# Second block's rotary embedding: the partner rows taken by VectorE in blocks of 32 rows

**Profile.** One profiled execution on the slowest core, in us unless ns is written; L12 is line 12 of the kernel. 1 busy time (PEld: TensorE's weight loads), 2 busy tenths in 40 slices (PEclk: granted clock), 3 DMA queues, 4 the chain that ended last, 5 costly groups with the idle time before them and its releaser, 6 DMA issues.

```text
span 1879.4 us, 24353 instructions
## 1 busy us (share of the span) xinstructions
PE 1675.6 (89%) x9332; PEld 1328.9 (71%) x9332; DVE 1080.3 (57%) x2050; ACT 652.0 (35%) x1245; POOL 507.6 (27%) x394
## 2 busy tenths in 40 slices
PE   6689999879899989989899799878999999987888
PEld 4345555437677768856666799878999888776676
DVE  2368788559999993342433588554544454226721
ACT  1313232223333332232323455443444443124401
POOL 0021012014556640012320011015566554013301
PEclk9789999989999999999999899999999999998889
DMA  9122243123444453312122455443344342342231
GB/s 357 45 101 90 101 146 135 67 79 134 171 154 169 178 191 101 101 39 79 66 70 67 142 183 180 161 155 117 135 152 136 113 135 101 101 152 99 68 101 56
DMA packets 63810, 231.69 MB, mean 123 GB/s; under 512 B 7392, under 2 KB 8416, under 8 KB 63312
## 3 DMA queue, kind: packets, MB, share of 16 engines
q1 hardware_dynamic: 61376, 220.75, 34.2%
q0 software_dynamic: 1744, 4.72, 0.8%
q10 hardware_dynamic: 576, 4.68, 0.6%
HBM read 229.08 MB, written 1.05 MB: 122 GB/s over the span
## 4 chain that ended last, share of the span: by engine, by line
PE 68%; DVE 24%; ACT 4%; issue 3%; DMA 1%; POOL 0%; DVEq 0%; SPq 0%; ACTq 0%; POOLq 0%
PE ps L214 17%; DVE junk L306 11%; PE ps L232 6%; PE ps L234 6%; PE ps L233 6%; PE ps L1110 3%; PE ps L1111 3%; PE ps L1112 3%; PE ps L1525 3%; PE ps L678 3%; PE ps L222 2%; PE ps L668 2%; PE ps L571 2%; DVE mod L312 2%; PE ps L276 2%
## 5 line engine op out<-in xcount | busy, mean ns | idle before, releaser
L241 ACT ACTIVATE weights_rounded<-ring 128x1024 fp32r<-128x1024 f32 x196 | 205.4, 1055 | 225.2 <-DMA ring<-in_up 118.2
L232 PE MATMUL ps<-h_hi,weights_rounded 128*128 128x512 f32 (+1 forms) x704 | 243.4, 346 | 41.0 <-POOL weights_rest L253 21.8
L306 DVE CUSTOM_DVE_ANT_0 junk<-ring,cond_rows 128x1024 f32<-128x1024 f32 x160 | 259.9, 1625 | 9.1 <-POOL scratch L962 0.6
L233 PE MATMUL ps<-h_lo,weights_rounded 128*128 128x512 f32 (+1 forms) x704 | 241.0, 342 | 0.0
L234 PE MATMUL ps<-h_hi,weights_rest 128*128 128x512 f32 (+1 forms) x704 | 240.6, 342 | 0.0
L247 DVE TENSOR_TENSOR weights_rest<-ring,weights_rounded 128x1024 fp32r<-128x1024 f32 x130 | 168.2, 1298 | 121.7 <-ACT weights_rounded L241 121.7
L253 POOL TENSOR_TENSOR weights_rest<-ring,weights_rounded 128x1024 fp32r<-128x1024 f32 x66 | 173.3, 2628 | 191.6 <-ACT weights_rounded L241 191.4
L214 PE MATMUL ps<-h,ring 128*128 128x512 f32 (+1 forms) x496 | 196.7, 553 | 10.4 <-DVE h L433 10.4
L232 PEld LDWEIGHTS ps<-h_hi,weights_rounded 128*128 128x128 f32 x704 | 136.4, 194 | 65.8 <-issue 47.3
L214 PEld LDWEIGHTS ps<-h,ring 128*128 128x128 f32 x496 | 94.9, 195 | 104.2 <-issue 95.0
L214 PE MATMUL ps<-mix,ring 128*128 128x256 f32 (+1 forms) x512 | 144.8, 447 | 13.4 <-DVE mix L898 4.7
(11 more groups left out here) (233 smaller groups left out, 3303.2 us busy)
## 6 DMA issues: line engine op xcount, KB each, us to landing
ring<-in_up SPq DMA_DIRECT2D x88, 512.0 KB, 3.5
ring<-in_ada_rest SPq DMA_DIRECT2D x80, 512.0 KB, 3.6
ring<-in_a_in SPq DMA_DIRECT2D x80, 512.0 KB, 3.5
ring<-in_down SPq DMA_DIRECT2D x44, 512.0 KB, 3.5
ring<-in_even SPq DMA_DIRECT2D x20, 512.0 KB, 3.7
ring<-in_ada_first SPq DMA_DIRECT2D x16, 512.0 KB, 10.5
ring<-in_wout SPq DMA_DIRECT2D x16, 512.0 KB, 3.5
ring<-in_odd SPq DMA_DIRECT2D x16, 512.0 KB, 3.5
```

What stands on the lines that cost most here:

```text
L232: te.matmul(bank[:, 0:n], wh[:, k, :], hi(k), start=k == 0, stop=False)
L233: te.matmul(bank[:, 0:n], wh[:, k, :], lo(k), start=False, stop=False)
L241: sc.activation(pair[0], place(*key), ACT.Copy).then_inc(*mark("rounded", *key))
L306: ins = ve.tensor_tensor_reduce(out=JUNK, in0=place("ada", j), in1=CREP[:, c * D:c * D + D], scale=1.0, scalar=0.0, op0=ALU.mult, op1=ALU. ...
```

**Old kernel.**

- median of 3 runs: 1881.57 us (1875.85 to 1883.57)
- profiled execution: its time, its span: 1880.73 us, 1879.4 us
- TensorE matmul busy: 1675.6 us (89%)
- VectorE busy: 1080.3 us (57%)
- ScalarE busy: 652.0 us (35%)
- GpSimd busy: 507.6 us (27%)
- permutation products of this block (L276 on `scratch`): 114 matmul instructions, two for each of 57 tiles, 1280.6 to 1774.9 us of the span
- mean granted TensorE clock: 0.949

**Reference program.**

```python
def apply_rope_2(t, cos, sin):
    half = HEAD_DIM // 2                       # 32
    t1, t2 = tf[..., :half], tf[..., half:]
    return jnp.concatenate([t1 * c - t2 * s, t2 * c + t1 * s], axis=-1)

def mixer_a(x, w_in, w_out, cos, sin):
    # 3 groups (window, stride), 16 heads of 64: q, k turned, v plain
    ...
        q = apply_rope_2(q.reshape(B_, S, A_HEADS_2, HEAD_DIM), cos, sin)
        k = apply_rope_2(k.reshape(B_, S, A_HEADS_2, HEAD_DIM), cos, sin)
        ...  # banded attention of each group
    ...  # groups weighed by their softmax sums
    return (o * jax.nn.silu(z)) @ w_out

def mixer_b(x, w_in, sinks, w_out, cos, sin):
    # 16 query heads, 2 key heads, window 128: q and k turned
    ...
```

**Change tried.** The permutation products of the second block are gone. ScalarE copies each tile into one of two new buffers (`YA`, `YB`); VectorE multiplies that copy by the sines, in four instructions of 32 rows each that write their result to the partner rows; GpSimd multiplies the copy by the cosines into the query or key tile and adds VectorE's result. The sine table carries the sign and is laid out by source row. ScalarE's copy of tile n now waits until tile n-2 has been read by both.

```diff
+    def dve_turn(key, y, tmp, free=()):
+        for e in free:
+            ve.wait_ge(*e)
+        ve.wait_ge(*at("copied", *key))
+        for r in range(0, 128, 32):
+            o = r ^ 32
+            ins = ve.tensor_tensor(tmp[o:o + 32, 0:SEQ], y[r:r + 32, :], CT[r:r + 32, C_SIN2:C_SIN2 + SEQ],
+                                   ALU.mult)
+        ins.then_inc(*mark("rope_sin", *key))
+
+    def pool_turn(key, y, dst, tmp):
+        po.wait_ge(*at("copied", *key))
+        po.tensor_tensor(dst, y, CT[:, C_COS2:C_COS2 + SEQ], ALU.mult).then_inc(*mark("rope_cos", *key))
+        po.wait_ge(*at("rope_cos", *key))
+        po.wait_ge(*at("rope_sin", *key))
+        po.tensor_tensor(dst, dst, tmp[:, 0:SEQ], ALU.add).then_inc(*mark("roped", *key))
...
+    YA = [SCR[:, 3328:3584], SCR[:, 3584:3840]]
...
     def pe_mixer_a(i):
...
-            if n:
-                key, work = a_rope(i, n - 1)
-                if n >= 3:
-                    te.wait_ge(*at("rope_sin", "a", i, n - 3))
-                pe_rope(key, at("copied", *key), QA[n - 1], ROPE2, work)
...
-        pe_values(i, 0, last_rope)
+        pe_values(i, 0)
         te.wait_ge(*at("roped", "a", i, 5))
...
     # act_mixer_a
             round_tile(i, n + 3)
-            act_copy_out(("a", i, n), BANK[6 + n % 2], QA[n])
+            if n >= 2:
+                sc.wait_ge(*at("rope_sin", "a", i, n - 2))
+                sc.wait_ge(*at("rope_cos", "a", i, n - 2))
+            elif i:
+                sc.wait_ge(*at("rope_sin", "a", i - 1, n + 4))
+                sc.wait_ge(*at("rope_cos", "a", i - 1, n + 4))
+            act_copy_out(("a", i, n), BANK[6 + n % 2], YA[n % 2])
...
     # dve_mixer_a
         for n in range(2 * NG):
             dve_rest(("a", i, n + 3), PAIR_A[(n + 3) % 5], a_free(i, n + 3))
-            if n:
-                key, work = a_rope(i, n - 1)
-                dve_rope(key, ROPE2, work, TA[n % 2], [at("roped", "a", i, n - 3)] if n >= 3 else [])
-        key, work = a_rope(i, 5)
-        dve_rope(key, ROPE2, work, TA[0], [at("roped", "a", i, 3)])
+            dve_turn(("a", i, n), YA[n % 2], TA[n % 2], [at("roped", "a", i, n - 2)] if n >= 2 else [])
...
     # dve_mixer_b
-        dve_rope(("b", i, 0), ROPE2, BANK[5], TB[0], [] if i else [at("roped", *KEYB)])
-        dve_rope(("b", i, 1), ROPE2, BANK[5], TB[1])
+        dve_turn(("b", i, 0), YB[0], TB[0], [] if i else [at("roped", *KEYB)])
+        dve_turn(("b", i, 1), YB[1], TB[1])
...
-    c[:, C_SIN2:C_SIN2 + SEQ] = np.tile(np.sin(ang).T, (2, 1))
+    c[:, C_SIN2:C_SIN2 + SEQ] = np.tile(np.sin(ang).T, (2, 1)) * np.where(p // 32 % 2, -1, 1)[:, None]
```

More of the change, by code:

```diff
@@ L27 @@
 AX = mybir.AxisListType
-C_IDENT, C_MEAN, C_BLK, C_PERM1, C_PERM2 = 0, 128, 256, 384, 512
-C_COS1, C_SIN1, C_COS2, C_SIN2 = 640, 896, 1152, 1408
-C_TRI, C_SEL, C_END = 1664, 1920, 2432
+C_IDENT, C_MEAN, C_BLK, C_PERM1 = 0, 128, 256, 384
+C_COS1, C_SIN1, C_COS2, C_SIN2 = 512, 768, 1024, 1280
+C_TRI, C_SEL, C_END = 1536, 1792, 2304
 V_C, V_ADAB, V_NG, V_CONV = 0, 16, 112, 144
@@ L98, in build @@
     xv, hv = v3(X, TOK), v3(H, TOK)
-    ROPE1, ROPE2 = (C_COS1, C_SIN1, C_PERM1), (C_COS2, C_SIN2, C_PERM2)
+    ROPE1 = (C_COS1, C_SIN1, C_PERM1)
     def hk(lo, n):
@@ L1336, in units_a, with pe_values @@
         return us
-    def pe_values(i, t, between=None):
+    def pe_values(i, t):
         vh3, vl3 = v3(HI, D), v3(LO, D)
@@ L1344, in pe_values @@
         for k in range(KD):
-            if between and k == 3:
-                between()
             c = slice(k * SEQ + 128 * t, k * SEQ + 128 * t + 128)
@@ L1352, in pe_values @@
         ins.then_inc(*mark("values", i, t))
-    def a_rope(i, x):
-        return ("a", i, x), BANK[4 + (x + 1) % 2]
     def pe_mixer_a(i):
@@ L1366, in pe_mixer_a @@
             pe_product3(("a", i, n), PAIR_A[n % 5], BANK[6 + n % 2], SEQ, xhi, xlo, "rest_pool" if n in A_POOL else "rest")
-            if n:
-                key, work = a_rope(i, n - 1)
-                if n >= 3:
-                    te.wait_ge(*at("rope_sin", "a", i, n - 3))
-                pe_rope(key, at("copied", *key), QA[n - 1], ROPE2, work)
-        def last_rope():
-            key, work = a_rope(i, 5)
-            te.wait_ge(*at("rope_sin", "a", i, 3))
-            pe_rope(key, at("copied", *key), QA[5], ROPE2, work)
-        pe_values(i, 0, last_rope)
+        pe_values(i, 0)
         te.wait_ge(*at("roped", "a", i, 5))
-        pe_scores(us, [[at("a_mixed", i - 1)] if i else [], [at("rope_sin", "a", i, 5)]])
+        pe_scores(us, [[at("a_mixed", i - 1)] if i else [], []])
         pe_values(i, 1)
@@ L1479, in pool_mixer_a @@
         for x in range(2 * NG):
-            key, work = a_rope(i, x)
-            pool_rope(key, at("copied", *key), QA[x], ROPE2, TA[(x + 1) % 2])
+            pool_turn(("a", i, x), YA[x % 2], QA[x], TA[x % 2])
         rest(i, 9)
@@ L1585, in build @@
     PB = [BIG[:, 768 * (j // 4) + 384 * (j // 2 % 2) + 128 * (j % 2):][:, 0:128 * (1 + j % 2)] for j in range(8)]
+    YB = [SCR[:, 2560:2816], SCR[:, 2816:3072]]
     MASKB = BIG[:, 1536:1920]
@@ L1619, in pe_mixer_b_pre @@
         pe_product_tokens(("b_pre", 1), BANK[2], SEQ, xk)
-        pe_rope(KEYB, at("copied", *KEYB), KB, ROPE2, BANK[1])
         te.wait_ge(*at("x_rest", 1, KD - 2))
@@ L1624, in act_mixer_b_pre @@
         sc.preload_act_table_set("natural_log_exp_and_others")
-        act_copy_out(KEYB, BANK[6], KB)
+        act_copy_out(KEYB, BANK[6], YB[0])
         sc.wait_ge(*at("product", "b_pre", 1))
@@ L1632, in dve_mixer_b_pre @@
     def dve_mixer_b_pre():
-        dve_rope(KEYB, ROPE2, BANK[1], TB[0])
+        dve_turn(KEYB, YB[0], TB[0])
         dve_split_x(1)
@@ L1641, in pool_mixer_b_pre @@
         po.dma_start(MASKB, d["masks"][:, MK_B:MK_B + 384]).then_inc(*mark("mask_in", 3, step=16))
-        pool_rope(KEYB, at("copied", *KEYB), KB, ROPE2, TB[0])
+        pool_turn(KEYB, YB[0], KB, TB[0])
     def pe_mixer_b(i):
@@ L1648, in part @@
             pe_product3(("b", i, s), b_pair(i, s), BANK[6 + s % 2], SEQ, xhi, xlo, "rest_pool" if b_on_pool(i, s) else "rest")
+        if i == 0:
+            te.wait_ge(*at("copied", *KEYB))
         part(0)
         part(1)
-        if i == 0:
-            te.wait_ge(*at("rope_sin", *KEYB))
-        pe_rope(("b", i, 0), at("copied", "b", i, 0), QB[0], ROPE2, BANK[5])
+        te.wait_ge(*at("copied", "b", i, 0))
         part(2)
-        te.wait_ge(*at("rope_sin", "b", i, 0))
-        pe_rope(("b", i, 1), at("copied", "b", i, 1), QB[1], ROPE2, BANK[5])
         te.wait_ge(*at("roped", "b", i, 0))
@@ L1675, in act_mixer_b @@
             round_tile(4 * i + s + 2)
-            act_copy_out(("b", i, s), BANK[6 + s], QB[s])
+            if i:
+                sc.wait_ge(*at("rope_sin", "b", i - 1, s))
+                sc.wait_ge(*at("rope_cos", "b", i - 1, s))
+            elif s == 0:
+                sc.wait_ge(*at("rope_sin", *KEYB))
+                sc.wait_ge(*at("rope_cos", *KEYB))
+            act_copy_out(("b", i, s), BANK[6 + s], YB[s])
         round_tile(4 * i + 4)
@@ L1704, in pool_mixer_b @@
     def pool_mixer_b(i):
-        pool_rope(("b", i, 0), at("copied", "b", i, 0), QB[0], ROPE2, TB[0])
-        pool_rope(("b", i, 1), at("copied", "b", i, 1), QB[1], ROPE2, TB[1])
+        pool_turn(("b", i, 0), YB[0], QB[0], TB[0])
+        pool_turn(("b", i, 1), YB[1], QB[1], TB[1])
         for s in range(2):
@@ L1922, in layout @@
     c[:, C_PERM1:C_PERM1 + 128] = perm(16)
-    c[:, C_PERM2:C_PERM2 + 128] = perm(32)
     t = np.arange(SEQ)
```

**Forecast.** The queue of VectorE's SBUF work and GpSimd's was to outlast TensorE, outweighing 24.5 us of removed products: 14 to 20 us more in mixer A, 0 to 3 in mixer B. Forecast 1897 us, 0.8% slower, range 1868 to 1913 us.

**Outcome.** Change in run time: +3.2%.

The changed kernel took 1939.72 us (median of 4 runs, 1937.67 to 1945.06), the kernel before 1881.33 us beside it: 1.0318 times as long, with a 95% interval of 1.0291 to 1.0346. It is 58.4 us slower, where 15 us slower was forecast and 1913 us was the upper end of the range.

A forecast was written before the change was run, and what follows sets the result against it.

The forecast's parts named there:

- TensorE sets the pace: Touched stretch: a tile takes TensorE 3.30 us, 0.43 us of it the permutation product; 57 fewer take 24.5 us off the path.
- VectorE's turns and GpSimd's operations cannot run at the same time: Turns read SBUF only, so VectorE's SBUF work and GpSimd's must queue: about 22 us for a round of six tiles.
- The turn was mis-sized: VectorE: a turn's four operations, each starting 0.08 us before the earlier one ends, were estimated at 1.35 us.
- the end of the queue: Mixer A round: the queue starts about 4.1 us in and takes about 22 us; last tile rotated at about 26 us.
- 2 x 0.58: GpSimd's share of the queue: 12 x 0.58 us for a round of six tiles, not advancing beside VectorE's SBUF work.
- The step that failed: Mixer A: TensorE reaches the scores at 21.6 us, waits over 4 us; each round 1.7 to 2.5 us longer, 14 to 20 total.
- its gain of 3.9 us: Mixer B: two query tiles queue the same way, so the 3.9 us gain is lost, with 0 to 3 us on top.
- The way to the other side: Short turns leave GpSimd gaps, the queue keeps up with TensorE, most of 24.5 us gained: about 1860 us; faster by over 0.5%: 0.2.

**Why the prediction was wrong.**

The main cause of the 58 us: each of mixer A's eight rounds makes six query and key tiles, then the values product, then the scores, and this values product waits for VectorE to make the rest of the last weight tile (the part of the weights that rounding leaves), and on VectorE that rest stands behind five turns. A turn is the product of one tile with the sines, in four instructions of 32 rows. TensorE stands still for 53.4 us in total, and its clock falls to the lower level behind each wait. With each turn made by one instruction instead of four, and only the move to the partner rows left out, the kernel took 1861.65 us, and that wait was 1.3 us in all. About half of the wait is owed to GpSimd, which holds the turns up: with its two operations cut to 8 columns it was 25.3 us.

Mixer A got 52.7 us longer (334.0 to 386.7 us in the profiles). This is the sum, read from the starts of the matmuls:

| term | us | from |
|---|---|---|
| 48 permutation products less, 0.41 us each | -19.8 | the matmuls around them, before and at full clock without them |
| TensorE waits for the last weight rest, eight times | +54.7 | last product to first values matmul, 55.7 us, less 0.12 us each, the usual distance of two matmuls |
| values matmuls at the lower clock behind the waits | +17.8 | first values matmul to the scores, 52.4 us, against 34.6 at full clock |

The wait is 54.7 us by starts and 53.4 us in the row of waits, which counts from the end of the last matmul. The 34.6 us come from the run in which 52 matmuls for nothing kept TensorE busy in the wait: its clock stayed at 1.00. There mixer A took 370.4 us instead of 386.7. The fill and the wait left behind it took 1.4 us more than the bare waits, so 16.3 us of the 17.8 were gained. In the median of the whole kernel that run gave back 18.4 us.

The profiled executions are 60.9 us apart. What mixer A doesn't explain, 8.8 us, lies in the first block, whose work is the same in both kernels; over all profiles the end of that block is spread over 10 us, and what makes this scatter stays open.

Step by step:

- That TensorE sets the pace and each product taken away gives 0.43 us was right: product tiles now follow each other in 2.88 us instead of 3.30.
- That VectorE's turns and GpSimd's operations cannot run at the same time was right, and it goes both ways: GpSimd's addition took 1.71 us beside VectorE and 0.73 us alone, and two of a turn's four instructions 0.86 us instead of 0.42. With GpSimd's two operations cut to 8 columns the kernel took 1898.47 us. The Trainium skill says so (SBUF — State Buffer, "SBUF: two separate sides"): the pair of ports that both use is locked for a whole instruction, for a VectorE operation with two SBUF inputs too; the trace agrees.
- The turn was mis-sized. I took 1.35 us for four instructions that overlap by 0.08 us; they took 1.71 us, since none starts before the one ahead of it has ended, nor does a rest behind them. Moving the result to other rows is not the cause, for without the move the four took 1.70 us. The Trainium skill (VectorE: DVE Perf Modes, "Two Vector instructions with no wait between them") states that an instruction whose input or output starts in another group of 32 partitions than the last one's waits for all earlier ones to finish. That fits all these durations, and for the output the trace agrees: with the move, a turn started 0.03 us after the end of the rest ahead of it; without it, input and output began in the rest's own group of rows, and it started 0.07 us before that end. For the input it is not shown, since no run kept the first row the same over four instructions.
- Even so the end of the queue was nearly met: the last rotated tile was forecast 26 us after the round's first product and came at 27.8 us. This is partly luck, for two sizes err against each other: rest and turn take 3.0 us a tile with nothing beside them, not 2.49, but GpSimd holds VectorE up by only 0.88 us a tile, not by 2 x 0.58.
- The step that failed is the next one, which placed TensorE's wait at the scores: "TensorE alone would now reach them at 21.6 us. So TensorE waits over 4 us", until the last tile is rotated at 26 us, which makes a round 1.7 to 2.5 us longer. It lets TensorE make the values before it waits. But the values need the last weight rest, which was ready 24.3 us into the round; only then could their 24 matmuls begin, and the scores started at 31.4 us, when the last rotated tile had been ready for 3.5 us. In the profiles a round got 7.1 us longer (from 40.1 to 47.2 us). With each rest put one turn earlier on VectorE, the work unchanged, the kernel took 1913.84 us.
- The clock was left out. It took 17.8 us, 2.2 us a round, which was missing even with the wait placed rightly.
- Mixer B was forecast at 0 to 3 us more, its gain of 3.9 us lost to the queue; its four rounds took 110.8 us instead of 110.6, and all behind mixer A 0.5 us less. TensorE there waits 2.0 us for rotated tiles and 1.4 us longer than before for the softmax; that these waits are what cancels the gain is not shown.
- The way to the other side, that the short turns leave GpSimd gaps and the kernel takes 1860 us, did not come about, because VectorE itself had no gap of over 0.03 us in a round from the first rest to the last turn, while GpSimd waited about 1.3 us a tile for it.

**What to carry to other kernels.**

When work moves to an engine that was not the bottleneck, add up its new time per tile in the order in which it issues (here 3.88 us against TensorE's 2.88), and then ask which of its outputs the bottleneck needs first, for everything queued ahead of that one is on the path. A short operation on all 128 rows that becomes four on 32 rows costs four times as much, not the same (here 1.71 us instead of 0.41). And a wait of TensorE of some microseconds has a second price in the clock behind it, which here was about a third of the first one (17.8 us on 54.7 us).

**What the runs showed of the hardware that was not expected.**

- VectorE operations on 32 rows at changing first rows did not overlap at all (0.43 us apart, four in 1.71 us), and the weight rest ahead of them did not either: the turn starts 1.26 us after it, where two rests in a row started 1.14 us apart. With the result written to the rows that were read, the turn too started 1.14 us after the rest.
- The hold-up between VectorE and GpSimd goes both ways at once: 0.88 us for VectorE and about 1.1 us for GpSimd in each tile of 3.88 us.
- Work that nobody reads made the kernel faster: 52 extra matmuls in each of eight rounds took 18.4 us off the time.
